# A ring load of the next pair of steps waits for the landing of the last weight sum

### What is the reference?

```python
def swiglu(x, w_gu, w_down):
    gate, up = jnp.split(x @ w_gu, 2, axis=-1)
    return (jax.nn.silu(gate) * up) @ w_down
...
x = x + 0.5 * swiglu(rms_norm(x, ffn1_norm[l]), ffn1_w_gu[l], ffn1_w_down[l])
...
x = x + (jax.nn.silu(h2 @ w_gate) * (h2 @ w_up)) @ w_down
```

### What does the change do?

When SyncE comes to the load of m2 of a pair that is not the first of its stage, it first waits until the t4 sum of the pair before has landed. SyncE issues in order, so the loads of m1 and p3 and the load of the sum m7 behind it wait too. There are 11 such places (three in `ffn1`, `ffn3` and `ffn4`, two in `ffn2`).

```diff
             for r in range(1, len(ring)):
                 n, t = ring[r]
                 if r >= RING:
                     old = ring[r - RING][0]
                     sp.wait_ge(S["w_split"], old + 1)
                     if old in kind_of and kind_of[old][0] in QUADS and kind_of[old][1] == "p3":
                         sp.wait_ge(S["sums"], sum_no[kind_of[old][0], "t2", kind_of[old][2]])
+                if n in kind_of and kind_of[n][0] in QUADS and kind_of[n][1] == "m2" and kind_of[n][2] > steps_of(kind_of[n][0])[0]:
+                    sp.wait_ge(*t4_added(kind_of[n][0], kind_of[n][2] - 2))
                 w = width(n)
                 sp.dma_start(RAW[:, r % RING, 0:w], d["tiles"][t, :, 0:w]).then_inc(w_loaded[r % RING], 16)
```

### Where does the old version spend its time?

One profiled execution on the slowest core, in us unless ns is written; L12 is line 12 of the kernel. 1 busy time (PEld: TensorE's weight loads), 2 busy tenths in 40 slices (PEclk: granted clock), 3 DMA queues, 4 the chain that ended last, 5 costly groups with the idle time before them and its releaser, 6 DMA issues.

```text
span 1274.0 us, 17252 instructions
## 1 busy us (share of the span) xinstructions
PE 1261.1 (99%) x6904; PEld 1056.8 (83%) x6904; DVE 988.3 (78%) x1140; ACT 840.9 (66%) x1083; POOL 68.3 (5%) x100
## 2 busy tenths in 40 slices
PE   9999999999999999999999999999999999999998
PEld 7888888889988887887787888888888898888877
DVE  5887777778558888786478867679887798698885
ACT  7676658766556666586466666666666857776663
POOL 0000000000000000000000000000000100000000
PEclk9999999999999999999999999999999999999999
DMA  9997648887686798868688786768899988867772
GB/s 351 312 329 225 239 160 287 278 265 222 180 285 257 267 301 294 309 220 254 229 292 306 227 268 183 265 262 248 299 313 288 318 253 252 327 213 263 264 242 74
DMA packets 49279, 331.90 MB, mean 261 GB/s; under 512 B 5484, under 2 KB 7788, under 8 KB 10160
## 3 DMA queue, kind: packets, MB, share of 16 engines
q1 hardware_dynamic: 34512, 230.88, 47.3%
q0 software_dynamic: 13536, 97.27, 30.9%
q10 hardware_dynamic: 1152, 2.66, 0.6%
HBM read 329.73 MB, written 65.02 MB: 310 GB/s over the span
## 4 chain that ended last, share of the span: by engine, by line
PE 76%; DMA 7%; issue 7%; DVE 7%; ACT 2%; POOL 0%; SPq 0%; POOLq 0%; ACTq 0%; DVEq 0%
PE ps L2916 19%; PE ps L2918 19%; PE ps L2917 19%; PE ps L2826 7%; DMA arena<-in_tiles 6%; DVE w_lo_part L1761 4%; PE ps L3049 2%; ACT w_hi_part L702 1%; DMA made_sums<-in_tiles 1%; PE ps L2937 1%; PE ps L2945 1%; PE ps L2950 1%; PE ps L570 1%; PE ps L2842 1%; PE ps L572 1%
## 5 line engine op out<-in xcount | busy, mean ns | idle before, releaser
L1761 DVE TENSOR_TENSOR w_lo_part<-w_raw,w_hi_part 128x2048 fp32r<-128x2048 f32 (+2 forms) x181 | 409.2, 2265 | 51.2 <-ACT w_hi_part L702 50.4
L702 ACT ACTIVATE w_hi_part<-w_raw 128x2048 fp32r<-128x2048 f32 (+1 forms) x180 | 341.3, 1897 | 86.6 <-PE ps L2918 67.2
L2916 PE MATMUL ps<-w_hi_part,x_hi 128*128 128x512 f32 (+1 forms) x680 | 267.8, 394 | 0.8 <-DVE w_lo_part L1761 0.5
L2918 PE MATMUL ps<-w_hi_part,x_lo 128*128 128x512 f32 (+1 forms) x680 | 258.9, 381 | 0.0
L2917 PE MATMUL ps<-w_lo_part,x_hi 128*128 128x512 f32 (+1 forms) x680 | 258.3, 380 | 0.0
L702 ACT ACTIVATE w_hi_part<-arena 128x2048 fp32r<-128x2048 f32 x78 | 148.5, 1914 | 86.4 <-DMA arena<-in_tiles 49.8
L1761 DVE TENSOR_TENSOR w_lo_part<-arena,w_hi_part 128x2048 fp32r<-128x2048 f32 x78 | 177.4, 2288 | 29.5 <-ACT w_hi_part L702 29.0
L2916 PE MATMUL ps<-w_hi_part,h_hi_part 128*128 128x512 f32 x464 | 183.9, 396 | 0.0
L2918 PE MATMUL ps<-w_hi_part,h_lo_part 128*128 128x512 f32 x464 | 181.0, 390 | 0.0
L2917 PE MATMUL ps<-w_lo_part,h_hi_part 128*128 128x512 f32 x464 | 180.8, 390 | 0.0
L2918 PEld LDWEIGHTS ps<-w_hi_part,x_lo 128*128 128x128 f32 x680 | 127.9, 188 | 25.1
(11 more groups left out here) (458 smaller groups left out, 1609.7 us busy)
## 6 DMA issues: line engine op xcount, KB each, us to landing
w_raw<-in_tiles SPq DMA_DIRECT2D x176, 1024.0 KB, 7.1
made_sums<-in_tiles POOLq DMA_DIRECT2D x60, 1024.0 KB, 8.9
arena<-made_sums SPq DMA_DIRECT2D x30, 1024.0 KB, 8.2
arena<-in_tiles POOLq DMA_DIRECT2D x21, 1024.0 KB, 11.1
arena<-in_tiles SPq DMA_DIRECT2D x9, 1024.0 KB, 7.6
mem_kv<-in_tiles POOLq DMA_DIRECT2D x6, 1024.0 KB, 10.6
w_raw<-in_tiles SPq DMA_DIRECT2D x3, 512.0 KB, 6.0
arena<-in_w_ukv POOLq DMA_DIRECT2D x1, 1536.0 KB, 8.6
```

Of the source, the lines that this page charges most:

```text
L702: nc.scalar.activation(WH[:, n % RING, 0:w], source(n), ACT.Copy).then_inc(S["w_hi"], 1)
L1761: nc.vector.tensor_tensor(WL[:, n % RING, 0:w], source(n), WH[:, n % RING, 0:w], ALU.subtract).then_inc(S["w_split"], 1)
L2916: nc.tensor.matmul(o, a_hi, w_hi, start=start, stop=False, skip_group_check=True)
L2918: return nc.tensor.matmul(o, a_lo, w_hi, start=False, stop=stop, skip_group_check=True)
```

### What were the times without the change?

| | before |
|---|---|
| time, median of 3 (range) | 1273.53 us (1272.91 to 1276.81) |
| profiled execution, its span | 1275.8 us, 1274.0 us |
| busy PE, VectorE, ScalarE | 99%, 78%, 66% |
| granted TensorE clock | 1.00 |
| ring loads (queue q1), all bytes: MB, share of 16 engines | 230.88, 47.3% |
| GpSimd's queue (q0): MB, share | 97.27, 30.9% |
| t4 sum, issue to landing, 15 of them: min / median / max | 8.6 / 11.1 / 12.7 us |
| DMA share, 481.5 to 494 us (a t4 sum under way) | 1.00 |
| DMA share, 494 to 500 us (just behind it, `ffn1`) | 0.82 |
| DMA share, 1216.6 to 1228 us (just behind one, `ffn4`) | 0.35 |

### What happened to the run time?

Change in run time: +0.73%.

The kernel with the change takes 1283.96 us (median of 4, 1281.88 to 1286.89) against 1273.87 us before (median of 4 here, of 3 in the table before): a ratio of 1.0073, with a 95% interval of 1.0058 to 1.0087. It is slower by 9 to 10 us (9.3 by the ratio, 10.1 by the medians). The profiled execution took 1282.04 us, its span is 1280.2 us, and the granted clock is 1.00.

The account below looks back on a forecast made before the run. TensorE, busy 99% of the span, was taken as the bound. The earlier t4 was to be used up by three held loads, and GpSimd's transfers to add about 10 us: likeliest 1282 us, range 1268 to 1297 us.

Parts of the forecast that it names:

- t4 lands some 3.5 us earlier: At the t4 sums: with m2 and m1 out of the way, the sum, 12.38 us before, should land some 3.5 us earlier.
- three loads take 7.8 us and 2 us of latency, 9.8 us: Between t4's landing and t2: m2, m1 and p3 start together, t2 needs p3 whole after 9.8 us; the gain is used up.
- GpSimd's term: In ffn1 to ffn3: GpSimd's megabyte transfer after m4's split delays p3 one to two us at eight places, about 10 us.
- the prediction's 10 us: At TensorE's turn between pairs, waiting for hidden blocks: the most the change can give, some 10 us.

### Why was the prediction right, and which step of it was not?

**The main cause.** The change moves three ring loads behind the landing of t4, the sum of weights that GpSimd's DMA adds, and t2, VectorE's sum for the next pair of steps, needs the third of them. In the trace VectorE now waits for that load at all eleven places, 13.6 us in all, where it did not wait before, and TensorE's wait for the hidden blocks behind it grew from 6.2 to 10.5 us (on its weight loads). With the three loads held just the same, but t2 made to read the first of them instead of the third, the kernel took 1273.5 us, 0.9984 of before, against 1.0062 and 1.0073 in two timings of the change. With one load held it took 1.0001 of before, with two 1.0002: the price begins where the third load has to follow. So the price goes with that wait; how it adds up to all of the 8 to 10 us is traced only in part (see what stays open).

**The step that t4 lands some 3.5 us earlier once m2 and m1 are out of its way: right.** At the eleven places t4 took 11.3 us on average before and 8.3 us after, 3.0 us less. The Trainium skill, page "DMA: Bandwidth & Descriptors", section "Queues, rings and completion order", says that each DMA engine takes turns between the queues that have work for it, packet by packet. By that rule t4, on GpSimd's queue, gets faster when SyncE's queue is empty, and the trace agrees: 7.9 to 9.0 us at these places with the ring loads held, and up to 12.7 with them.

**The step that three loads take 7.8 us and 2 us of latency, 9.8 us, and use up the gain: right.** t2 started 9.8 to 11.4 us behind the landing, 10.2 on average, where it had started 6.7 us behind it. From the issue of t4 it is 18.0 us before and 18.5 us after: 3.0 us won, 3.5 us lost. The share of SyncE's queue in the profile (2.6 us of all 16 engines for a megabyte) was enough to size it, though its parts are not each confirmed: SyncE's queue moved 3.5 MB in that time at the first place, not three blocks alone (3.1 MB), and no row gave the 2 us of latency, which was an estimate.

**The step that GpSimd, once m4 is split, starts a transfer in the middle of the three loads, which costs the third one to two more us at eight places, about 10 us, and nothing in `ffn4`, where there is none: this failed.** It took the split of m4 (the block that t4 completes) to follow the landing, as before, when GpSimd's transfers were issued 4.5 to 6.3 us behind it. In the changed kernel ScalarE's split of m4 waits for TensorE to give back a buffer instead, so GpSimd issued them 6.5 to 7.6 us behind the landing, and its queue moved at most 0.02 MB before t2 started: the transfer came too late to stand in the way. In `ffn4`, without any such transfer, t2 waits for its load as elsewhere and starts 10.1 us behind the landing on average, against 10.3 us at the eight other places: 0.2 us, not one to two. That `ffn4` lost just 0.3 us in the trace has another reason: its pairs were already stalling before (0.54 and 1.01 us at two turns). With the wait in `ffn4` alone the kernel took 1.0011 of before, with the wait in the other three stages 1.0065, so the place of most of the price was as forecast, but not by the mechanism given for it.

**How much of it was luck.** Without GpSimd's term the prediction's sum comes out even: the three loads just use up the gain. The 8.5 us of loss in its 1282 us all came from that term. So it is in good part luck that the measured 1283.96 us lies so near. That the kernel gets slower, and that it is the third load that t2 waits for, was foreseen and shown.

**What the sum did not have.** Landing earlier was worth less than the prediction's 10 us to begin with. With t2 freed from the third load, it still started 17.2 us behind the issue of t4 (18.0 before), 8.1 to 9.5 us behind the landing and not 6.5: ScalarE's split of m4 then waits for TensorE to give back a buffer. All stalls of the eleven pairs together were 5.0 us (342.8 us before, 337.8 us with none left). So the change could win 5 us in the pairs, and stood to lose all that t2 came late.

**What stays open.** In the two traces of the changed kernel the eleven pairs are 3.5 and 3.9 us longer, less than half of the 8 to 10 us that were timed. A part is rare and large: in one execution with the wait at eight places, two pairs took 37.1 and 36.2 us instead of about 31, because t2 waited 4.7 and 4.2 us for the third load, TensorE stood still, and its granted clock fell to 0.50, the 1.2 GHz level, for some microseconds. There t4 took 10.1 to 10.2 us, not 7.8 to 8.6 as at the six other places, and at the first of the two the DMA engines moved 8 GB/s in its last 2 us, so that the held loads waited for a few last packets; GpSimd's transfer then did come among them (0.5 to 0.7 MB before t2), and t2 started 11.4 and 11.5 us behind the landing. The Trainium skill, page "TensorE: Matmul & The Clock Gate", section "Part 1: The HAM clock gate (the "warmup" mystery)", says that TensorE falls to half its clock when it idles and gets the full one back when it has been busy, which agrees with these rows. Why those packets were late is not shown, nor how often it happens. A further 2.6 to 2.7 us lie in the first feed-forward stage of both traces of the changed kernel, in code that the change does not touch. Two other kernels with the same wait in `ffn1` to `ffn3` do not show that stall. The kernel with one load held also opened `ffn1` 2.5 us late in its trace, without that stall, and cost nothing by its timing. And 4.3 us of one trace (2.4 us of the one with t2 reading the first load) lie in the layer behind `ffn3`, where the DMA share fell to 0.25 for 4 us; no run here shows whether these belong to the change or to those executions.

### What carries over to other kernels?

Before a prefetch is held back to let an urgent transfer pass, count what then has to come behind it, and find the consumer that needs the last of it, not the first: here one or two held megabytes were free and the third was not. The engines' time for a megabyte (a queue's share of the span over its bytes) sized the new delay here (9.8 us forecast, 10.2 measured on average), and it must be set against the slack that the next consumer had. And a transfer that lands earlier pays only until the next wait: look up what the waiting engine would wait for next, and when the transfers that hang on its work will then be issued. Here they came later behind the landing than forecast, and missed the loads that they were to collide with.

### What did the runs show of the hardware?

- SyncE's queue alone, with the held loads outstanding, ran the DMA engines at a share of 1.02 and 424 GB/s (434.8 to 438.8 us of the changed kernel's trace), while t4, GpSimd's sum of one block, moved at 134 GB/s and a share of 0.71 with nothing but 0.01 MB of other transfers beside it (653.9 to 661.8 us): it is slow by itself, and holding other loads away from it leaves the engines partly idle.
- A transfer has landed only with its last packets: in the trace with the wait at eight places one t4 sum moved 8 GB/s at a share of 0.04 in its last 2 us, and all that was held for its landing waited for that.
- Stalls of TensorE of 4.0 and 3.5 us made two pairs of steps 5 to 6 us longer: the granted clock stood at 0.50 behind them, and a matmul of 512 columns took 0.43 us in place of 0.23.
